# Router weights held still in four column groups, keys kept as logarithms, and a finer order in cross attention

### What does this kernel compute?

```python
# gated recurrence, 4 heads of 128 channels, 512 tokens
q = jax.nn.silu(q_raw)
z = f_raw
log_f = jnp.logaddexp(jnp.log(lb), jnp.log1p(-lb) + jax.nn.log_sigmoid(z))
k = (1.0 - lb) * jax.nn.sigmoid(-z)
...
b = jnp.cumsum(lfb, axis=2)
diff = b[:, :, :, None, :] - b[:, :, None, :, :]
decay = jnp.exp(jnp.where(causal, diff, -jnp.inf))
scores = jnp.einsum('bhtk,bhsk,bhtsk->bhts', qb, kb, decay)

# cross attention, 4 heads of 128
q = rms_norm((h @ w_q).reshape(bsz, seq, X_HEADS, X_DH), qn_gain)
logits = jnp.einsum('bshd,bmhd->bhsm', q, k) * (X_DH ** -0.5)
p = jax.nn.softmax(logits, axis=-1)
o = jnp.einsum('bhsm,bmhd->bshd', p, v).reshape(bsz, seq, X_WIDTH)
return o @ w_o

# router: 4 groups + 16 experts = 20 columns
g_logits = (t @ w_rg) + b_rg
e_all = jnp.einsum('nd,dge->nge', t, w_re) + b_re
```

### What was edited?

Three parts. The router holds the weights of four k-steps in four groups of 32 columns of the array while 128 tokens move, in two rounds; a group's partial sums land on its own 32 partitions, VectorE copies them to SBUF, and one product with a stacked identity (sum4) sums the four groups and turns them back. The keys of the recurrence are kept as logarithms: log k = log(1-lb) - f - log(1+exp(-f)), added to the running sum b, so a level's key operand is one exponential by ScalarE, where it was a product by GpSimd; the key tile KK and the end-of-tile keys XX come out of exponentials too. In cross attention the transposes of one tile's queries are set in the middle of the next tile's query product, ScalarE and VectorE take their work in a matching order, and the output products, the router's transposes and the router are interleaved differently.

```diff
-    out = [("qx", 0)] + halves("hxT", T - 1) + [("qx", 1), ("qxT", 0)] + pair("lx", 0) + [("qx", 2), ("qxT", 1)]
-    out += pair("pxT", 0) + pair("lx", 1) + [("px", 0), ("qx", 3), ("qxT", 2)]
...
-    return out + halves("hfT", 2) + halves("hfT", 3) + [("rt",), ("rank",)]
+    out = [("qx", 0)] + halves("hxT", T - 1) + [("qxT", 0), ("qx", 1)] + pair("lx", 0) + [("qxT", 1), ("qx", 2)]
+    out += pair("pxT", 0) + pair("lx", 1) + [("px", 0), ("qxT", 2), ("qx", 3)]
...
+    out += [("xx", 3, 1), ("rp", 0), ("rp", 1), ("rp", 2)] + halves("hfT", 3) + [("rp", 3)]
+    return out + [("rt",), ("rank",)]
@@ TensorE
                 def queries_x(t):
+
                     emptied(pe, sem, "hxT", t, 1)
-                    token_product(("qx", t), t, w, WIDTH)
+                    if t == 0:
+                        token_product(("qx", t), t, w, WIDTH)
+                        return
+                    turned, bank = open_bank("qxT", t - 1), open_bank("qx", t)
+                    for k in range(K):
+                        if k == K // 2:
+                            pe.wait_ge(sem["qx_ready"], t)
+                            for h in range(HEADS):
+                                last = nc.tensor.transpose(turned[:, h * P:(h + 1) * P],
+                                                           TOK[:, (t - 1) % 2, h * P:(h + 1) * P], idn)
+                            close(last)
+                        last = nc.tensor.matmul(bank, HT[:, k, t * P:(t + 1) * P], w[:, k, :], start=k == 0,
+                                                stop=k == K - 1)
+                    close(last)
                 def router(t):
+
                     emptied(pe, sem, "hfT", t, 1)
-                    return group(banks[at % BANKS][:, t * N_ROUTE:(t + 1) * N_ROUTE],
-                                 [(HT[:, k, t * P:(t + 1) * P], wr_sb[:, k, :]) for k in range(K)])
+                    bank = open_bank("rp", t)
+                    for n in range(2):
+                        for j in range(4):
+                            k = 4 * n + j
+                            last = nc.tensor.matmul(bank[32 * j:32 * j + 32, 0:P],
+                                                    router_sb[:, k * N_ROUTE:k * N_ROUTE + 32],
+                                                    HT[:, k, t * P:(t + 1) * P], start=n == 0, stop=n == 1)
+                    close(last)
...
                 ffn_transposes(1)
                 project_x(2 * T - 2)
+                ffn_transposes(2)
                 project_x(2 * T - 1)
-                at = PRODUCTS.index(("rt",))
-                emptied(pe, sem, *PRODUCTS[at - BANKS])
                 router(0)
                 router(1)
                 pe.wait_ge(sem["product"], PRODUCTS.index(("xx", T - 1, 1)) + 1)
                 pe.sem_inc(w_used, 1)
-                ffn_transposes(2)
+                router(2)
                 ffn_transposes(3)
-                router(2)
-                open_bank("rt")
-                close(router(3))
+                router(3)
+                bank = open_bank("rt")
+                for t in range(T):
+                    emptied(pe, sem, "rp", t)
+                    last = nc.tensor.matmul(bank[:, t * N_ROUTE:(t + 1) * N_ROUTE], PARTS_T[:, t, :], sum4,
+                                            start=True, stop=True)
+                close(last)
@@ ScalarE
-                    em.empty(nc.scalar.activation(E1, bank, ACT.Exp, scale=-1.0), "f", h)
-                    act.wait_ge(sem["act_emptied"], em.count)
+                    own.done(nc.scalar.activation(E1, bank, ACT.Exp, scale=-1.0))
+                    own.need()
                     own.done(nc.scalar.activation(L1, E1, ACT.Ln, bias=1.0))
-                    own.done(nc.scalar.activation(L2, E1, ACT.Ln, bias=1.0, scale=lb[:, h:h + 1]))
-                    own.need()
-                    nc.scalar.activation(S1, L1, ACT.Exp, scale=-1.0).then_inc(sem["forget"], 1)
+                    nc.scalar.activation(L2, E1, ACT.Ln, bias=1.0, scale=lb[:, h:h + 1]).then_inc(sem["forget"], 1)
...
+                    nc.scalar.activation(KK, E1, ACT.Exp, scale=-1.0, bias=c_lb[:, h:h + 1]).then_inc(sem["keys"], 1)
...
-                        own.done(nc.scalar.activation(d[:, :, 0, :], d[:, :, 0, :], ACT.Exp, scale=-1.0))
                         nc.scalar.activation(d[:, :, 1, :], d[:, :, 1, :], ACT.Exp).then_inc(sem["decay"], 1)
...
+                        nc.scalar.activation(k[:, :, 0, :], d[:, :, 0, :], ACT.Exp, scale=-1.0,
+                                             bias=c_lb[:, h:h + 1]).then_inc(sem["kL"], 1)
+                        if n == 2:
+                            keys(h)
...
+                    nc.scalar.activation(XX, EQ, ACT.Exp, scale=-1.0, bias=c_lb[:, h:h + 1]).then_inc(sem["kd_ready"], 1)
...
                 queries_x(0)
+                queries_transposed(0)
                 queries_x(1)
-                queries_transposed(0)
                 exponentials_x(0)
                 exponentials_x(1)
+                queries_transposed(1)
@@ VectorE
                 def log_decays(h):
+
                     dve.wait_ge(sem["forget"], h + 1)
-                    return own.done(nc.vector.tensor_tensor(L2, L2, L1, ALU.subtract))
+                    own.done(nc.vector.tensor_tensor(L2, L2, L1, ALU.subtract))
+                    em.empty(nc.vector.tensor_tensor(E1, em.take("f", h), L1, ALU.add), "f", h)
+                    return own.count, em.count
...
+                    nc.vector.tensor_tensor(BK, BB, E1, ALU.add).then_inc(sem["b_ready"], 1)
...
-                    nc.vector.scalar_tensor_tensor(KK, E1, one_lb[:, h:h + 1], S1, ALU.mult, ALU.mult)\
-                        .then_inc(sem["b_ready"], 1)
...
-                def softmax(t):
+                def softmax(t, queries=None):
                     peak_x(2 * t)
                     peak_x(2 * t + 1)
+                    if queries:
+                        queries_x(queries)
                     normalised_x(2 * t)
                     normalised_x(2 * t + 1)
...
+                def router_parts(t):
+                    em.empty(nc.vector.tensor_copy(PARTS_T[:, t, :], em.take("rp", t)[:, 0:P]), "rp", t)
+                router_parts(0)
+                router_parts(1)
+                router_parts(2)
                 transposed_tokens("hfT", 3, G_FFN)
+                router_parts(3)
```

More of the change, by code:

```diff
@@ L150, in halves @@
         return [(name, t, 0), (name, t, 1)]
-    out = [("qx", 0)] + halves("hxT", T - 1) + [("qx", 1), ("qxT", 0)] + pair("lx", 0) + [("qx", 2), ("qxT", 1)]
-    out += pair("pxT", 0) + pair("lx", 1) + [("px", 0), ("qx", 3), ("qxT", 2)]
-    out += pair("pxT", 1) + pair("lx", 2) + [("px", 1)] + halves("xx", 0) + [("qxT", 3)]
+    out = [("qx", 0)] + halves("hxT", T - 1) + [("qxT", 0), ("qx", 1)] + pair("lx", 0) + [("qxT", 1), ("qx", 2)]
+    out += pair("pxT", 0) + pair("lx", 1) + [("px", 0), ("qxT", 2), ("qx", 3)]
+    out += pair("pxT", 1) + pair("lx", 2) + [("px", 1), ("xx", 0, 0), ("qxT", 3), ("xx", 0, 1)]
     out += pair("pxT", 2) + pair("lx", 3) + [("px", 2)] + halves("xx", 1) + halves("hfT", 0)
-    out += pair("pxT", 3) + halves("xx", 2) + [("px", 3)] + halves("hfT", 1) + halves("xx", 3)
-    return out + halves("hfT", 2) + halves("hfT", 3) + [("rt",), ("rank",)]
+    out += pair("pxT", 3) + halves("xx", 2) + [("px", 3)] + halves("hfT", 1) + [("xx", 3, 0)] + halves("hfT", 2)
+    out += [("xx", 3, 1), ("rp", 0), ("rp", 1), ("rp", 2)] + halves("hfT", 3) + [("rp", 3)]
+    return out + [("rt",), ("rank",)]
 CROSS = cross_products()
@@ L202 @@
 PRODUCTS = products()
-ON_VECTOR = ("hT", "hxT", "hfT", "q", "lv", "dS", "lg", "pv", "xa", "xo", "pxT", "xx", "rt", "rank")
+ON_VECTOR = ("hT", "hxT", "hfT", "f", "q", "lv", "dS", "lg", "pv", "xa", "xo", "pxT", "xx", "rp", "rt", "rank")
 def emptied_by(name):
@@ L216 @@
     EMPTIED["dve"].insert(EMPTIED["dve"].index(("dS", h - 1)) + 1, ("q", h))
+    EMPTIED["dve"].remove(("f", h))
+    EMPTIED["dve"].insert(EMPTIED["dve"].index(("lv", h - 1, LEVELS - 2)) + 1, ("f", h))
 PER_TILE = 6
@@ L240 @@
     "sigma_g", "g_ready",
-    "forget", "queries",
+    "forget", "queries", "keys",
     "b_ready",
@@ L392, in hybrid_block @@
         lb = sb("lb", [HEADS])
-        one_lb = sb("one_lb", [HEADS])
         small = sb("small", [256])
@@ L403, in hybrid_block @@
         OAB = XC.rearrange("p (k t) -> p k t", k=2 * HEADS)
-        E1, L1, L2, S1 = (XC[:, 512 * n:512 * n + 512] for n in range(4))
+        E1, L1, L2, KK = (XC[:, 512 * n:512 * n + 512] for n in range(4))
         G = XC[:, 2048:4096].rearrange("p (t n) -> p t n", t=T)
@@ L414, in hybrid_block @@
         SC_ODD = AB[:, N_RELU * SEQ:(N_RELU + 1) * SEQ]
-        BB, KK, QQ, SCT, KDT, XX = (AB[:, 512 * n:512 * n + 512] for n in range(6))
+        BK, BB, QQ, SCT, KDT, XX = (AB[:, 512 * n:512 * n + 512] for n in range(6))
         SIGMA = TOK[:, 0, :]
@@ L449, in hybrid_block @@
```

(114 more changed lines are left out.)

### What does the profiler show before the change?

The page is one execution under the profiler, slowest core; times in us unless marked ns, Lnnn a source line. Parts: engine busy times, 40 slices in busy tenths (PEclk is TensorE's granted clock), DMA queues, the critical chain, the costliest instruction groups (busy, mean ns, idle before and its releaser), DMA issues. The chain is left out here.

```text
span 1533.3 us, 15275 instructions
## 1 busy us (share of the span) xinstructions
PE 1360.1 (89%) x4737; PEld 737.8 (48%) x4738; DVE 705.4 (46%) x1597; ACT 477.6 (31%) x1281; POOL 147.6 (10%) x191
## 2 busy tenths in 40 slices
PE   5999998998998929999799999998899894799992
PEld 2544545665545614444355444455564453344441
DVE  3263798976423321111134539989672244112112
ACT  4434714544223301111143345345431322011110
POOL 1100002220000020100020000122100001100002
PEclk9999999999999959999999999999999897799997
DMA  9771310004112156999762130100402024499975
GB/s 310 294 295 55 110 55 1 1 1 165 55 55 110 56 192 227 353 383 356 267 235 71 55 110 0 55 1 1 165 1 99 11 110 159 169 346 345 345 279 192
DMA packets 92920, 233.56 MB, mean 152 GB/s; under 512 B 8433, under 2 KB 11057, under 8 KB 92849
## 3 DMA queue, kind: packets, MB, share of 16 engines
q1 hardware_dynamic: 70688, 159.18, 28.7%
q0 software_dynamic: 18304, 67.15, 11.3%
q10 hardware_dynamic: 3856, 6.35, 1.3%
HBM read 188.62 MB, written 44.04 MB: 152 GB/s over the span
## 5 line engine op out<-in xcount | busy, mean ns | idle before, releaser
L615 PE MATMUL bank<-ring,HT 128*128 128x512 f32 (+1 forms) x1184 | 510.1, 585 | 11.2 <-DVE QT L2085 4.0
L615 PEld LDWEIGHTS bank<-ring,HT 128*128 128x128 f32 x1184 | 223.5, 193 | 261.5 <-issue 242.9
L2076 DVE TENSOR_TENSOR QT<-KT,bank 128x256 f32<-128x256 f32 x32 | 13.5, 421 | 236.9 <-ACT KT L1380 236.9
L615 PE MATMUL bank<-ring,XC 128*128 128x512 f32 x256 | 119.5, 607 | 0.9 <-issue 0.9
L615 PE MATMUL bank<-AR,QT 128*128 128x512 f32 x256 | 115.6, 594 | 1.6 <-DVE QT L2085 1.0
L1380 ACT ACTIVATE KT<-bank 128x256 f32<-128x256 f32 x32 | 12.3, 385 | 261.5 <-PE bank L615 261.5
L759 PE MATMUL bank<-HT,ring 128*128 128x512 f32 x192 | 91.4, 599 | 0.0
L994 PE MATMUL bank<-idn,XC 128*128 128x128 f32 x256 | 35.0, 282 | 46.3 <-DMA XC<-expert_tokens 46.3
L1388 ACT ACTIVATE HT<-bank 128x512 f32<-128x512 f32 x64 | 38.2, 597 | 105.6 <-PE bank L615 105.6
L615 PEld LDWEIGHTS bank<-AR,QT 128*128 128x128 f32 x256 | 46.1, 190 | 49.6 <-issue 48.1
L615 PEld LDWEIGHTS bank<-ring,XC 128*128 128x128 f32 x256 | 46.8, 195 | 45.3 <-issue 45.3
(11 more groups left out here) (276 smaller groups left out, 1980.0 us busy)
## 6 DMA issues: line engine op xcount, KB each, us to landing
ring<-in_w_gu SPq DMA_DIRECT2D x32, 2048.0 KB, 12.4
AR<-in_w_dn SPq DMA_DIRECT2D x32, 1024.0 KB, 14.7
ring<-in_w_in SPq DMA_DIRECT2D x12, 2048.0 KB, 9.2
XC<-expert_tokens POOLq DMA_DIRECT2D x32, 512.0 KB, 7.5
expert_outputs<-HT POOLq DMA_DIRECT2D x32, 512.0 KB, 6.5
expert_tokens<-SC POOLq DMA_DIRECT2D x6, 2048.0 KB, 23.1
ring<-in_w_out SPq DMA_DIRECT2D x4, 2048.0 KB, 7.9
ring<-in_x_wk SPq DMA_DIRECT2D x2, 2048.0 KB, 10.7
```

The lines of the kernel that those rows point to most:

```text
L615: last = nc.tensor.matmul(bank, a, b, start=n == 0, stop=n == len(pairs) - 1)
```

### How long did it take before?

| | before |
|---|---|
| median of 3 runs | 1534.87 us (1533.2 to 1535.02) |
| profiled execution: its own time / its span | 1534.87 us / 1533.3 us |
| PE busy, share of the span | 1360.1 us, 89% |
| DVE / ACT / POOL busy | 705.4 / 477.6 / 147.6 us |
| mean granted TensorE clock | 0.951 |
| router products, 128x20, 128 passes | 14.8 us busy, 265 ns mean |
| query-key products of cross attention (L880), 64 passes | 21.4 us busy, 14.6 us idle ahead of them, ended by ACT QT L1116 |
| level products (L778), 512 passes in two groups | 68.9 us busy, 10.2 us idle ahead of them, ended by DVE CB L1778 |

### What happened to the run time?

The kernel now needs 2.7% less time.

The changed kernel takes 1491.09 us (median of 4 runs, 1489.21 to 1493.47) against 1534.03 us before: ratio 0.9725, 95% interval 0.9703 to 0.9747. It is faster by 43 us, about twice what was forecast. The profiled execution has a span of 1489.3 us, against 1533.3.

A forecast was written before the change was run, and what follows sets the result against it. TensorE, busy 89% of the span, was taken as the bound, so only its idle time and the router's passes could be won. Cross attention 6 + keys 3.5 + router 1.5 = 11 us a layer, 22 for two: 1513 us, range 1505 to 1525.

The forecast's parts named there:

- the price of the waits for the turned queries: Cross attention: logits wait 7.3 us a layer for the turned queries; about 6 us of it expected to go.
- Keys, forecast 3.5 us a layer: Recurrence: ScalarE makes keys in one exponential, GpSimd leaves the chain, VectorE loses a 0.75 us product; 3.5 us counted.
- the added VectorE pass: Recurrence: VectorE gains two passes of about 0.7 us a head; one lands before the last scores, giving part back.
- the 5.1 us ahead of level 0: Recurrence: level 0 waits 2.9 us in the first head, about 0.74 in each later one, together 5.1 us.
- Router, forecast 1.5 us a layer: Path to the choice of experts: 3 us go if four groups overlap, serial end returns about 1.5; net 1.5 us.
- about twofold: Router: assumed overlap of the four column groups over 64 passes of 128 columns, by which 3 us go.
- The serial end: Router, last tile: transpose, its copy, router product, another copy, summing product; gives back about 1.5 us.
- The prediction's loss of 1 us without overlap: Router: if the four column groups do not overlap, the net gain of 1.5 us becomes a loss of 1 us.
- The way to slower: Router and recurrence: narrow products don't pipeline, and the added VectorE pass delays every head by 0.7 us; 1547 us; slower 0.06.
- The prediction's rival of 1547 us: Slower case: 1534.9 + 21.4 + 5.6 - 14.6 = 1547 us, from unpipelined router products and delayed heads; chance of slower 0.06.
- 64 x 0.17: Router, slower case: 64 narrow products each taking their own 0.28 us, given as 10.7 us more a layer.

### Why the forecast had the direction and missed the size

The forecast was 1513 us within 1505 to 1525; the kernel took 1491 us, 43 us below the one before.

**The main cause.** Cross attention's new order brings 12.9 us a layer, 26 us in all, on the stretch from the first query product to the router. Of these, 7.3 us are the three waits of 3.2, 2.3 and 1.8 us for ScalarE's copy of the turned queries. About 5 us more are the passes behind the first two waits: in the kernel before their granted clock averaged 0.74 and 0.68 of the full 2.4 GHz, with 6 us and 3 us at 0.50, which is 1.2 GHz; the profile after has 1.00 there. The rest, about 0.6 us, was not taken apart. That the waits caused the low clock was shown by filling them in the old order with products that nobody reads: the clock was 1.00 again, the stretch from the first to the third pair of logits took 4.7 us a layer less, and the kernel with more work took 1528.7 us instead of 1535.4. With the new order alone it took 1516.7 us.

**The step that failed most: the price of the waits for the turned queries.** The prediction said that the change could win only TensorE's idle time and the router's own passes, and so it expected about 6 of the 7.3 us of recorded waits a layer to go and nothing more. The waits went as it foresaw, all 7.3 us of them, but it put the slow passes behind them at nothing; the price was nearly 13 us. It could be seen before: eight logit passes took 3.78 us behind the 3.2 us wait and 1.99 us behind the third, and the granted clock of the first stretch was 0.50. The Trainium skill, page "TensorE: Matmul & The Clock Gate", section "What's actually happening", puts it so that the throttled 1.2 GHz is the default state and activity releases it. The waits agree with this, with passes at half rate behind a wait of 3.2 us and a granted clock of 1.00 where the same wait was filled. A TensorE that the records show busy is not always enough, as the fall to 0.50 in the midst of the old router's passes shows, of which more below.

**Keys, forecast 3.5 us a layer, measured 4.3 us.** The prediction counted idle time: the waits ahead of each head's level 0 and for GpSimd's key product. In the second and third head the two waits that went (0.47 and 0.74 us) stood for 1.7 us of delay, 0.5 us more than their idle records, and the added VectorE pass gave 0.27 us back at the scores, as forecast in kind: 26.57 us a head became 25.13. The fourth head gained 1.0 us and the first 0.4 us. The first head's wait, 2.9 of the 5.1 us ahead of level 0, still was 2.3 us. With the keys put on top of the new order the kernel took 11.1 us less for both layers, of which 8.7 are these; 1.8 us lie in the attention of layer 2, of which more below.

**Router, forecast 1.5 us a layer, between the two profiles 3.3 us** (9.26 us from its start to its end before with two sets of transposes, 5.13 after with one, a set being 0.88). The prediction took the four column groups to overlap about twofold, which was too low: a pass came every 0.030 us instead of 0.109 us, and with all passes in one group every 0.111 us, so the overlap is 3.7-fold, and without it the kernel took 1502.2 us. The Trainium skill, page "TensorEngine Tiling (Array Packing)", section "Theoretical Speedup", gives up to 4 for a dimension of at most 32; the 3.7 here agrees. The serial end cost 0.94 us for the last tile's transposed tokens and 1.07 us for the summing product. The prediction's loss of 1 us without overlap should have been 1.5 us by its own terms; with one group and a granted clock of 1.00 the stretch from the router to the ranking took 15.9 us, against 13.9 us for the old router with the same transposes in it.

With the old router in the new order the kernel took 1505.6 us, 14.5 us more than with the groups. In the first layer the stretch from the router to the ranking took 7.1 us more. The missing overlap is 5.2 us of this, less the 1.07 us of the summing product that the old router doesn't need, and the rest, 3.0 us, is the clock: in a run of 48 passes of 20 columns it fell from 1.00 to 0.50, and the transposes and last passes ran at half rate. So the router part is worth 3.3 us a layer against the old kernel's interleaving, and 7.1 us a layer in the new order. The three parts taken one after the other, order, keys, router, were worth 18.7, 11.1 and 14.5 us; the order's own share is that low since it made the old router slower by 4.2 us a layer.

**A rest that the change doesn't explain.** The attention of layer 2 ran 2 us faster after than before, with the clock back at full sooner behind a wait of 2.85 us that both kernels have (0.91 against 0.83 granted over 20 us). In layer 1 it was the other way round, 0.74 against 0.83 and 0.5 us slower. The kernel with all of the router's passes in one column group has the same instructions there and took 105.0 us for the stretch of layer 2 where the one after took 102.5.

**The way to slower.** The prediction's rival of 1547 us had narrow products that take their own 0.28 us each; they came every 0.030 us. (Its 64 x 0.17 is 10.9 us and not 10.7, which changes nothing.) VectorE's added passes did not delay each head by 0.7 us either: the add to the running sum fell mostly into idle time, and the scores' wait grew by 0.27 us.

### What carries over to other kernels?

Price a TensorE wait by the pace of the passes behind it as well as by its idle record: compare the same group of passes behind a wait and without one, and read the granted clock of the stretch. Here 7.3 us of idle time cost 12.9 us. A cheap test is to fill the wait with products that nobody reads; here the kernel got 6.7 us faster by it, which showed that the clock was part of the price.

The router's products with their 20 moving columns owe most of their gain to the four column groups: 0.030 us a pass, against 0.111 us turned round in one group and 0.109 us as they were. Turned round in one group they were no shorter, but the clock stayed at 1.00 and the kernel took 1502.2 us, 3.4 us less than with the old router in the same order. When one part of a change is judged alone, look at the granted clock of the parts that it moves closer together; here the new order alone cost the old router 4.2 us a layer.

### What did the runs show of the hardware?

- Useless work made the kernel faster: 14 products of 128x512 (of 0.86 us each) in six waits, 6.7 us less in all.
- A TensorE that the records show busy can lose its clock. Back to back, 48 passes of 20 moving columns on 128 weight columns went from a granted clock of 1.00 to 0.50 some 4 to 5 us after their start, in both layers of both kernels that have such a run; 48 passes of 128 columns on 32 weight columns at nearly the same spacing (0.111 against 0.109 us) stayed at 1.00. Which of the two widths decides was not separated. Nor is it shown that the length of the run does: in the profile before, 32 such passes, 16 transposes and 32 passes stayed at 1.00, and in the run with the filled waits the clock fell to 0.50 for 3 us in the same sequence.
- Four column groups with full 128-row products overlapped 3.7-fold: 0.030 us a pass against 0.111 us in one group, with records of the same length, 0.27 us. A weight load of 32 columns shows as 0.11 us; 48 of them fit into 1.25 us with four groups.
